# Queries and keys turned two heads at a time in both blocks, and the mixture's branch taken ahead of the last expert's end

## The edit

In the first block the sixteen turns of a layer become ten: six turns of two neighbouring heads (128 columns) and four of one latent head each. A key that four heads share is copied twice side by side (`PAIR_KEYS`) and turned once. In the second block the eight index turns become four and the sixteen head turns eight, again with copies of the shared keys. A head then reads partitions 0 to 63 or 64 to 127 of the turned tile. At the mixture's end VectorE and ScalarE take the branch before the last expert's sums, cut weights of the next step there, and start the norm of tile 0 before tile 1 is summed. The cut expert weights' ring is reordered so that the next step's buffer is free first.

```diff
@@ first block @@
+        def unit_columns(u):
+            if u < 2:
+                return zc(AQ + u * P, P), zc(AK + u * P, P)
+            if u < PAIRS:
+                v = u - 2
+                q = zc(BQ + v * P, P)
+                return (q,) if v % 2 else (q, lambda t: PAIR_KEYS[:, t, v // 2 * P:(v // 2 + 1) * P])
+            h = u - PAIRS
+            return zc(QC + h * 96, 96), zc(KF + h * 96, 96)
...
+        def qk_at(h):
+            u = unit_of(h)
+            rows = slice(0, 96) if u >= PAIRS else slice(h % 2 * HD, h % 2 * HD + HD)
+            key = u - 1 if len(unit_columns(u)) == 1 else u
+            return (rows, u % 4 // 2, u % 2, slice(0, SEQ)), (rows, key % 4 // 2, key % 2, slice(SEQ, 2 * SEQ))
@@ turn_heads @@
-                if a is not None:
-                    d = heads[a]
-                    for k in range(d["nk"]):
...
-                        for j in range(2):
-                            for t in range(NT):
-                                ins = T.transpose(bank[b][0:dk, (2 * j + t) * P:(2 * j + t + 1) * P], (d["q"], d["k"])[j](t, k), ident[:, :])
-                        ins.then_inc(s_qkt, 1)
+                u = unit_begun(a)
+                if u is not None:
+                    b = 6 + u % 2
+                    at(T, s_qkl, n0 + u - 1 if u >= 2 else 0)
+                    dk = unit_rows(u)
+                    for j, x in enumerate(unit_columns(u)):
+                        for t in range(NT):
+                            ins = T.transpose(bank[b][0:dk, (2 * j + t) * P:(2 * j + t + 1) * P], x(t), ident[:, :])
+                    ins.then_inc(s_qkt, 1)
@@ tensor_index @@
-                if i < IDX_HEADS:
-                    at(T, s_ih, n0 + i if i >= 1 else 0)
-                    for j in range(2):
-                        for t in range(NT):
-                            c0 = IQ + i * HD if j == 0 else IK
-                            tr = T.transpose(bank[6][0:HD, (2 * j + t) * P:(2 * j + t + 1) * P], Z[:, t, c0:c0 + HD], ident[:, :])
+                if i < IDX_HEADS and i % 2 == 0:
+                    g = i // 2
+                    at(T, s_ih, IDX_PAIRS * l + g if g >= 1 else 0)
+                    for t in range(NT):
+                        if g == 0:
+                            T.transpose(bank[6][:, (2 + t) * P:(3 + t) * P], INDEX_KEYS[:, t, :, :].rearrange("p a b -> p (a b)"), ident[:, :])
+                        tr = T.transpose(bank[6][:, t * P:(t + 1) * P], Z[:, t, IQ + g * P:IQ + (g + 1) * P], ident[:, :])
@@ tensor_mix2 @@
-                    T.wait_ge(s_ih, IDX_HEADS * (l + 1))
-                    at(T, s_qkh, n0 + a if a >= 1 else 0)
-                    for j in range(2):
+                    T.wait_ge(s_ih, IDX_PAIRS * (l + 1))
+                    at(T, s_qkh, n0 + g if g >= 1 else 0)
+                    for j in range(2 if g < 7 else 1):
                         for t in range(NT):
-                            ins = T.transpose(bank[6][0:HD, (2 * j + t) * P:(2 * j + t + 1) * P], (d["q"], d["k"])[j](t), ident[:, :])
+                            x = SHARED_KEYS[:, t, :] if (g, j) == (6, 1) else Z[:, t, PAIR_COLUMNS[g][j]:PAIR_COLUMNS[g][j] + P]
+                            ins = T.transpose(bank[6][:, (2 * j + t) * P:(2 * j + t + 1) * P], x, ident[:, :])
@@ vector_prepare_2, ahead of the index's start @@
+                V.tensor_copy(INDEX_KEYS[:, t, :, :], Z[:, t, IK:IK + HD].unsqueeze(1).to_broadcast([P, 2, HD]))
@@ end of the mixture, VectorE @@
+        def vector_engine_after(q):
+            name, e = ("half", 0, 0), EXPERTS - 1
+            lo_cut(STEP[name], (0,))
+            vector_sums(q, e)
+            vector_add(q, e, 0, signal=False)
+            vector_stats(0)
+            vector_norm(("ln2", 1), 0)
+            vector_add(q, e, 1, signal=False)
+            lo_tile(name, 0, gain_of(name))
+            lo_cut(STEP[name], (1,))
+            vector_stats(1)
+            vector_norm(("ln2", 1), 1)
@@ end of the mixture, ScalarE @@
-        def scalar_engine_after():
-            hi_cut(STEP["half", 0, 0], (0,))
+        def scalar_engine_after(q):
+            for u in range(2):
+                K.wait_ge(q["mm"], 1 + max(p for p in range(len(PIECES)) if p % CUT_RING in (2 + 2 * u, 3 + 2 * u)))
+                hi_cut(STEP["half", 0, 0], (u,))
+            scalar_sums(q, EXPERTS - 1)
...
-        vector_experts(q, 2)
-        scalar_experts(q, 3)
+        vector_experts(q, 2, ends=False)
+        scalar_experts(q, 3, ends=False)
         with nc.If(again > 0):
```

More of the change, by code:

```diff
@@ L39 @@
 IDX_HEADS, TOPK = 8, 64
+IDX_PAIRS = IDX_HEADS // 2
 ROT2 = 16
@@ L133 @@
 HEAD, _ = numbered(_heads)
+MIX_TURNS = (NA_HEADS + GQA_HEADS) // 2 + MLA_HEADS
 _qk = []
 for _name, _c in _heads:
-    _qk.append((_name, _c * (2 if _name[0] == "memory" else 1)))
+    _qk.append((_name, {"memory": 2 * _c, "mix2": _c // 2, "mix": MIX_TURNS}[_name[0]]))
 QKTURN, _ = numbered(_qk)
@@ L232, in program @@
         AH, AL = (x[:, :, :].rearrange("p a (k n) -> p (a k) n", n=SEQ) for x in (dh, dl))
+        INDEX_KEYS, SHARED_KEYS = ropeb, U[:, :, 0:2 * HD]
+        PAIR_KEYS = U[:, :, 768:768 + GQA_KV * P]
         SM = S[:, 2048:3072].rearrange("p (b t n) -> p b t n", b=2, t=2)
@@ L268, in program @@
         CUT_HI, CUT_LO = ([d[:, i, :] for i in range(2)]
-                          + [w[:, b, :, :].rearrange("p (q a) n -> p q (a n)", a=2)[:, i, :] for b in range(2) for i in range(4)]
+                          + [w[:, b, :, :].rearrange("p (q a) n -> p q (a n)", a=2)[:, i, :] for b in (1, 0) for i in range(4)]
                           for d, w in ((dh, wh), (dl, wl)))
@@ L378, in program, with unit_of, unit_begun, unit_rows @@
         HEADS = {"mix": mixer_heads, "memory": memory_heads, "mix2": mixer2_heads}
[L380 to L386, removed]
+        PAIRS = (NA_HEADS + GQA_HEADS) // 2
+        def unit_of(h):
+            return h // 2 if h < 2 * PAIRS else h - PAIRS
+        def unit_begun(a):
+            return None if a is None or (a < 2 * PAIRS and a % 2) else unit_of(a)
+        def unit_rows(u):
+            return P if u < PAIRS else 96
+        def unit_columns(u):
[7 more added lines that the diff above has]
+            return zc(QC + h * 96, 96), zc(KF + h * 96, 96)
+        def unit_at(u):
+            return slice(0, unit_rows(u)), u % 4 // 2, u % 2, slice(0, SEQ * len(unit_columns(u)))
+        def qk_at(h):
[3 more added lines that the diff above has]
+            return (rows, u % 4 // 2, u % 2, slice(0, SEQ)), (rows, key % 4 // 2, key % 2, slice(SEQ, 2 * SEQ))
         def rounds(heads):
-            n, lag = len(heads), lag_of(heads)
+            n, lag = len(heads), 1 if heads[0]["nk"] == 2 else 2
             for i in range(n + lag + 3):
@@ L406, in program, with first_pass_done, second_pass_done @@
         LAST_SUMS[STEP["ffn", 0]] = HEAD["memory", 0] + MEM_HEADS
+        def first_pass_done(e):
+            e.wait_ge(passes[0]["ua"], 2 * EXPERTS)
+            e.wait_ge(passes[0]["mm"], len(PIECES))
+        def second_pass_done(e):
+            e.wait_ge(passes[1]["ua"], 2 * EXPERTS)
+            e.wait_ge(passes[1]["mm"], len(PIECES))
         def load_step(s, srcs):
@@ L683, in turn_rows, with turn_heads @@
             T.wait_ge(s_xlo, 4 * TURN[name] + 4)
[L685 to L688, removed]
+        def turn_heads(name):
+            heads, h0, n0 = HEADS[name[0]], HEAD[name], MIX_TURNS * name[1]
             for i, (a, b_, c_, d_) in rounds(heads):
-                if a is not None:
-                    d = heads[a]
-                    for k in range(d["nk"]):
[L693 to L699, removed]
-                        for j in range(2):
-                            for t in range(NT):
-                                ins = T.transpose(bank[b][0:dk, (2 * j + t) * P:(2 * j + t + 1) * P], (d["q"], d["k"])[j](t, k), ident[:, :])
-                        ins.then_inc(s_qkt, 1)
+                u = unit_begun(a)
[7 more added lines that the diff above has]
+                    ins.then_inc(s_qkt, 1)
                 if c_ is not None:
@@ L713, in turn_heads @@
                     d, b = heads[b_], b_ % 2
[L714 removed]
+                    T.wait_ge(s_qkl, n0 + unit_of(b_) + 1)
                     if b_ >= 2:
@@ L717, in turn_heads @@
                         T.wait_ge(s_max, h0 + b_ - 1)
+                    q, kk = ([m[x] for m in (QKH, QKL)] for x in qk_at(b_))
                     for t in range(NT):
[L719 to L722, removed]
+                        ins = three(halves(b)[:, t, :], q, kk, t, True, True)
                     ins.then_inc(s_sc, 1)
@@ L833, in tensor_gates, with half_rows @@
                     half_piece(STEP["gate2", l] + i, t, u, (xh, xl))
+        def half_rows(h):
+            return slice(h % 2 * HD, h % 2 * HD + HD)
         def tensor_index(l):
@@ L867, in turn_attended @@
                 T.wait_ge(s_av_out, h0 + 4)
-                T.wait_ge(s_qkh, QKTURN["mix2", l] + 16)
```

(159 more changed lines are left out.)

7 lines of the change are left out of this document (5 added, 2 removed).

## The program it belongs to

```python
def first_block(x, ...):                 # two layers
    for l in range(2):
        x = norm(x + mixer_1(x))         # 4 windowed heads, 8 heads that share 2 keys, 4 latent heads
        x = norm(x + cross_attention(x, mem))
        x = norm(x + (swiglu(x) if l == 0 else mixture_of_8_experts(x)))

def hybrid_mixer_2(h, ...):              # in each of the second block's two layers
    logits = einsum('bqhd,bsd->bqhs', qi, ki)              # index: 8 heads, one shared key
    idx = top_k(sum(relu(logits) * wi), 64)
    o_a = attention(qa, ka, va, only=idx)                  # 4 heads, one shared key
    o_b = moba_attention(qb, kb, vb)                       # 4 heads, a key each
    o_c = diff_attention(qc, kc, vc)                       # 4 heads of two halves, a key each
    merged = sigmoid(ga) * (o_a @ w_a) + sigmoid(gb) * (o_b @ w_b) + sigmoid(gc) * (o_c @ w_c)
    return merged @ w_out
```

## Baseline

| what | before |
|---|---|
| time, median of three runs | 3028.55 us (3028.04 to 3029.01) |
| profiled execution's own time | 3023.66 us |
| its span | 3022.2 us |
| TensorE busy, share of the span | 2895.3 us, 96% |
| VectorE busy | 2055.1 us, 68% |
| ScalarE busy | 1563.8 us, 52% |
| first block, layer 0, 128 to 193 us: TensorE / VectorE / ScalarE busy | 62.97 / 49.71 / 41.92 of 65 us |
| second block, layer 0, 2060 to 2172 us: the same | 109.24 / 79.42 / 67.87 of 112 us |
| end of the mixture, 1734 to 1760 us: the same, and granted clock | 12.37 / 18.92 / 8.94 of 26 us, 0.59 |

### Its profile

One profiled execution on the slowest core, in us unless ns is written; L12 is line 12 of the kernel. 1 busy time (PEld: TensorE's weight loads), 2 busy tenths in 40 slices (PEclk: granted clock), 3 DMA queues, 4 the chain that ended last, 5 costly groups with the idle time before them and its releaser, 6 DMA issues.

```text
span 3022.2 us, 36426 instructions
## 1 busy us (share of the span) xinstructions
PE 2895.3 (96%) x13901; PEld 2387.8 (79%) x13901; DVE 2055.1 (68%) x2727; ACT 1563.8 (52%) x1945; POOL 129.5 (4%) x139
## 2 busy tenths in 40 slices
PE   6999999899999999999999989999999999999999
PEld 5788788777777888888888768877778788777787
DVE  5777544567747888988898764577655545766644
ACT  2453344246335777777777643435454444355533
POOL 2100000110000000000000000010000000100000
PEclk9999999999998999999999989999999999999999
DMA  7425366453446999999999755443455555443453
GB/s 216 166 95 179 117 209 205 106 191 109 160 158 251 361 331 346 371 356 333 336 377 356 251 168 195 158 165 111 153 167 192 184 177 199 139 141 126 159 189 126
DMA packets 302404, 629.48 MB, mean 208 GB/s; under 512 B 19768, under 2 KB 136560, under 8 KB 302224
## 3 DMA queue, kind: packets, MB, share of 16 engines
q1 hardware_dynamic: 281952, 553.52, 52.3%
q10 hardware_dynamic: 15248, 58.72, 5.6%
q0 software_dynamic: 5024, 14.82, 2.2%
HBM read 625.94 MB, written 1.05 MB: 207 GB/s over the span
## 4 chain that ended last, share of the span: by engine, by line
PE 82%; DVE 10%; ACT 4%; DMA 2%; issue 1%; POOL 0%; SPq 0%; ACTq 0%; DVEq 0%; POOLq 0%
PE bank L599 21%; PE bank L601 20%; PE bank L600 20%; PE bank L770 9%; DVE w_lo L1251 5%; ACT w_hi L2078 2%; DMA raw_gu<-in_w_in 2%; PE bank L1005 1%; PE bank L730 1%; PE bank L913 1%; PE bank L922 1%; PE bank L781 1%; PE bank L1025 1%; PE bank L659 1%; ACT xT_hi L2104 0%
## 5 line engine op out<-in xcount | busy, mean ns | idle before, releaser
L599 PE MATMUL bank<-w_hi,xT_hi 128*128 128x512 f32 (+2 forms) x2544 | 1005.3, 395 | 53.5 <-DVE w_lo L1251 18.7
L601 PE MATMUL bank<-w_hi,xT_lo 128*128 128x512 f32 (+2 forms) x2544 | 982.9, 386 | 0.0
L600 PE MATMUL bank<-w_lo,xT_hi 128*128 128x512 f32 (+2 forms) x2544 | 981.5, 386 | 0.0
L1251 DVE TENSOR_TENSOR w_lo<-raw_gu,w_hi 128x2048 fp32r<-128x2048 f32 (+2 forms) x238 | 531.7, 2261 | 185.7 <-ACT w_hi L2078 184.5
L599 PEld LDWEIGHTS bank<-w_hi,xT_hi 128*128 128x128 f32 x2544 | 482.3, 190 | 163.9 <-issue 32.8
L2078 ACT CAST w_hi<-raw_gu 128x2048 fp32r<-128x2048 f32 (+2 forms) x238 | 442.6, 1888 | 324.8 <-DMA raw_gu<-in_w_in 120.9
L601 PEld LDWEIGHTS bank<-w_hi,xT_lo 128*128 128x128 f32 x2544 | 480.9, 189 | 97.8
L600 PEld LDWEIGHTS bank<-w_lo,xT_hi 128*128 128x128 f32 x2544 | 482.9, 190 | 90.3 <-issue 1.0
L1733 DVE TENSOR_TENSOR down_lo<-raw_down,down_hi 128x2048 fp32r<-128x2048 f32 x55 | 126.1, 2293 | 312.0 <-ACT down_hi L2273 312.0
L2273 ACT CAST down_hi<-raw_down 128x2048 fp32r<-128x2048 f32 x55 | 104.9, 1907 | 242.5 <-PE bank L770 242.0
L1789 DVE TENSOR_TENSOR w_lo<-gates,w_hi 128x1024 fp32r<-128x1024 f32 (+1 forms) x150 | 168.7, 1169 | 0.9 <-DVE row_params L1838 0.6
(11 more groups left out here) (345 smaller groups left out, 3992.7 us busy)
## 6 DMA issues: line engine op xcount, KB each, us to landing
raw_gu<-in_w_in SPq DMA_DIRECT2D x152, 512.0 KB, 4.5
raw_down<-in_ffn_w_down ACTq DMA_DIRECT2D x55, 1024.0 KB, 5.0
raw_gu<-in_moe_w_gu SPq DMA_DIRECT2D x90, 512.0 KB, 7.3
gates<-in_moe_w_gu SPq DMA_DIRECT2D x82, 512.0 KB, 7.2
raw_gu<-in_ffn_w_gate SPq DMA_DIRECT2D x82, 512.0 KB, 4.6
raw_gu<-in_ffn_w_up SPq DMA_DIRECT2D x82, 512.0 KB, 5.7
gates<-in_moe_w_down SPq DMA_DIRECT2D x66, 512.0 KB, 6.1
raw_gu<-in_moe_w_down SPq DMA_DIRECT2D x48, 512.0 KB, 6.6
```

What stands on the lines that cost most here:

```text
L599: T.matmul(acc, ah[:, tok], bh, start=start, stop=False)
L600: T.matmul(acc, ah[:, tok], bl, start=False, stop=False)
L601: return T.matmul(acc, al[:, tok], bh, start=False, stop=stop)
L1251: V.tensor_tensor(wl[:, par, 4 * u:4 * u + 4, 0:width], raw_half(s, u)[:, :, 0:width], wh[:, par, 4 * u:4 * u + 4, 0:width].bitcast(F32), ...
```

## A guess before measuring

TensorE was taken to set the pace wherever heads are worked on. Savings of 6 + 13 + 5 = 24 us from 3028.55 us gave 3004.5 us, range 2994 to 3016 us.

## Measured

The edit cost 0.65% of the run time.

| | before | after |
|---|---|---|
| median (five executions each) | 3028.04 us (3022.21 to 3029.01) | 3049.91 us (3041.09 to 3054.52) |
| profiled execution, span | 3022.2 us | 3047.2 us |
| mean granted clock of TensorE | 0.989 | 0.973 |
| head stretch, first block, layer 0 and layer 1 | 44.4 and 44.4 us | 63.1 and 65.7 us |
| index and heads, second block, layer 0 and layer 1 | 144.2 and 144.2 us | 138.5 and 138.5 us |

The change is slower: ratio 1.0065, 95% interval 1.0039 to 1.0090. The head stretch is taken from the first transpose of queries and keys to the start of the last values' products, the second block's from the wait on its chain ahead of the copy of the first index turn to the first weight cut behind its heads.

The account below looks back on a forecast made before the run.

Parts of the forecast that it names:

- the first block's term: First block's heads: 28 fewer transposes a layer, 3.8 us; 3 us a layer kept, 6 us for two layers.
- the balance of the rounds: First block's head rounds: three engines nearly balanced, little slack from score to transpose, so 3 us a layer kept.
- the three terms: Savings of 6 us in the first block, 13 us in the second, 5 us at the mixture's end.
- The second block: Index and heads: 96 transposes to 40 a layer, 7.7 us; 6.5 us a layer kept, 13 us for two.
- The mixture's end: Behind the last expert: tile 0 some 4.7 us earlier, tile 1 about 5.5 us earlier; 5 us counted.
- The way to the other side: Mixture's end: ScalarE's weight cuts delay later steps, head rounds trade work for waits; about 3036 us, slower 0.04.

## Looking back

### Why the prediction was wrong

It gave 3004.5 us with a range of 2994 to 3016; the change took 3049.91 us.

**The step that failed is the first block's term.** The prediction took 28 removed transposes a layer as 3.8 us of TensorE time, kept 3 us of it, and counted -6 us for two layers. The two layers' head stretches grew by 18.7 and 21.3 us instead, +40 us. Main cause: TensorE's clock fell to half in both layers at the start of the heads, and stayed there for most of the stretch (mean granted clock 0.63 from 147 to 211 us, 1.00 before). The transposes that were taken out had also broken up the waits at the pipeline's start: without them TensorE waits 1.08 us for the first cut and then 1.97 us for the first head's exponentials, where before it waited 1.06 and then 0.89 us. With unread products put into the early waits and nothing else changed, the kernel took 3004.93 us in the median, all six executions between 3001.4 and 3006.4 us, with the clock at 1.00 in both layers of the profiled one; the change as it is took 3042.0 to 3057.2 us in twelve executions on the same chip. The other way round, a wait of 1.81 us added there to the kernel before, with its transposes all there, made it 3070.12 us against 3028.83 us and dropped the clock in both layers.

The Trainium skill says in "TensorE: Matmul & The Clock Gate", under "What's actually happening", that "the default state is throttled, and activity releases the throttle", with 1.2 and 2.4 GHz as its two levels. The traces agree with the levels: windows that hold no change of clock read 0.50 or 1.00, with 22 and 46 instructions in 5 us of head rounds. They don't show that being busy is enough: from 155 to 200 us TensorE read 5.00 of 5 us busy in each window, and the clock stayed at 0.50.

**The prediction read the balance of the rounds, and not the pipeline's start.** It argued that maximum, exponential and transpose have little slack and would give a little back. In full rounds at 2.4 GHz they do: the stretch went from 44.4 to 42.4 us with the waits filled, 2.0 us a layer where 3 were kept. It didn't ask what TensorE does in the first rounds, when nothing else is in its queue. The trace of the kernel before had the two short waits there. With the clock held the three terms come to 4.0, 11.4 and 4.7 us, 20.1 of the 24 counted, which by estimate is some 3008 us and inside the range: the clock is what failed, not the sizes.

**Rounds that are thinner were not the trouble by themselves.** With only the long wait filled, one layer of the profiled execution kept 1.00 through all sixteen heads, while the other fell after waits of 1.08 and 0.61 us; the layer that held had waits of 1.08 and 0.62 us. So the long wait is shown to matter, and whether the short ones drop the clock is not fixed by their length.

**What made the fall dear is that the clock didn't return.** In the kernel before with the added wait it was back after 24 and 21 us in the two layers, before the latent heads; in the changed kernel only with the first latent head, at 0.50 for some 48 us in layer 0. Putting the removed transposes back into the later rounds, as unread work, didn't bring it back earlier (3056.57 us in the median, the clock at 0.50 up to the first latent head). Whether it is the products on partitions 64 to 127, the wider transposes or the order of the round was not settled.

**The second block was right, and counted a little high.** The prediction counted 13 us for 56 transposes a layer taken from TensorE; the stretch went from 144.2 to 138.5 us in both layers, 11.4 us. It has gate products in nearly every round, and its clock reads 0.99 over the stretch on both sides.

**The mixture's end was right.** The prediction had tile 0's norm begin some 4.7 us earlier and tile 1's 5.5 us, with the branch beside the last expert, and counted 5 us. From the cast of the last expert's sums to the statistics of tile 0 it was 9.29 us and is 4.52 us, to those of tile 1 20.75 and 15.29 us. That the total came to 4.7 us is in part luck: 6.3 us were gained behind the cast and 1.6 us lost to a fall of the clock ahead of it, which the prediction didn't look for.

**The way to the other side was named with the wrong engine.** The prediction feared about 3036 us if ScalarE's two weight cuts held the last sums while the head rounds only traded TensorE work for waits. The cuts end 3.2 us ahead of the cast of these sums, and the head rounds gained 2.0 us a layer where the clock held; TensorE's clock wasn't named. With the first block's heads turned singly and the rest of the change left in, the kernel took 3012.79 us in the median against 3031.02 us, ratio 0.9941 (0.9894 to 0.9988).

### What to carry to other kernels

Work that is taken out of TensorE's queue may have been filling a wait. Before removing it, look at the start of each pipeline, not only at its full rounds, and read the granted clock window by window: the busy share of an engine at 0.50 looks exactly like that of one at 1.00. Where a short wait can't be avoided at a place like this, unread products in it can pay: here they were worth 47 us (3052.0 to 3004.9 us). Their cost was small: at 1.00 the head stretch was 42.4 us with all three waits filled, and 42.2 us in the layer that held the clock with only the long one filled.

### What the runs showed that was not expected

- Waits of one or two us, with products between them, were enough: the clock fell behind 1.08 and some 1.95 us of waiting in both layers of two traces of the change, while behind 1.06 and 0.89 us it held in both layers of the trace of the kernel before.
- The lengths of the waits don't decide it alone. Behind 1.08 and 0.6 us it fell in one layer and held in the other of the same execution. At the mixture's last expert, waits of 0.84 and 1.49 us stand among the same products on both sides: before, the clock held 1.00, and after, its mean was 0.54 from 1764.5 to 1768.2 us. What else decides stays open.
- The kernel before seems to lose the clock at times as well. Five executions on the first chip took 3022 to 3029 us; on three other chips 23 of 43 took 3020 to 3033 us and 20 took 3045 to 3080 us; the mean clock is 0.982 or less in these and 0.986 or more in the others. That those lost the clock in a layer of the first block is inferred from their mean clock; no trace of one was taken.
- At 0.50 the paired 64-row heads kept TensorE's product row busy for 5.00 of 5 us over 45 us and the clock didn't rise; in each of the seven traced layers of paired heads that lost it, it rose only behind the first 96-row scores, 1.1 to 2.4 us behind them in five and 6.2 and 6.7 us in layer 1 of the change's two traces.
